# The softmax denominator of an attention tile, inverted on VectorE by a reciprocal instead of on ScalarE by Ln and Exp

### What is the reference?

```python
for g, (window, dilation) in enumerate(ATTN_GROUPS):      # (128, 1), (512, 4), (2048, 16)
    q = rmsnorm(qkv[:, :, g, 0], q_norm[g])
    k = rmsnorm(qkv[:, :, g, 1], k_norm[g])
    o, lse = dilated_window_attention(q, k, qkv[:, :, g, 2], window, dilation)
    outs.append(o)                                        # o = sum(p * v) / l,  lse = m + log(l)
    lses.append(lse)
wts = jax.nn.softmax(jnp.stack(lses), axis=0)
o = jnp.einsum("gbsh,gbshe->bshe", wts, jnp.stack(outs))
```

### Which lines change?

The inverse of l is computed in place by VectorE, at the head of `dve_fin`, ahead of the product that uses it. ScalarE's two activations and the wait for the sum of l leave `act_fin`. The result is signalled by the same semaphore `s_li`.

```diff
     def act_fin(self, e, n):
         if n >= 2:
             self.act_ao(e, n - 2)
-        l = self.lt[n % 2]
-        e.wait_ge(self.s_lt, n + 1)
-        e.activation(out=l[:, :], in_=l[:, :], func=AF.Ln).then_inc(self.s_ll, 1)
-        e.wait_ge(self.s_ll, n + 1)
-        e.activation(out=l[:, :], in_=l[:, :], func=AF.Exp, scale=-1.0).then_inc(self.s_li, 1)
...
     def dve_fin(self, e, n):
+        l = self.lt[n % 2]
+        e.wait_ge(self.s_lt, n + 1)
+        e.reciprocal(out=l[:, :], in_=l[:, :]).then_inc(self.s_li, 1)
         e.wait_ge(self.s_li, n + 1)
         e.wait_ge(self.s_ot, n + 1)
```

### Where does the old version spend its time?

How to read it: one execution, slowest core, us unless ns; L and a number is a source line. 1 busy time by engine, 2 the same in 40 slices (tenths; PEclk the granted TensorE clock), 3 DMA queues, 4 the chain that set the end, 5 groups by cost and what they waited for, 6 DMA issues and landing times. The chain is left out here.

```text
span 6555.3 us, 83587 instructions; the slowest of 8 cores (6487.5 to 6555.3 us)
## 1 busy us (share of the span) xinstructions
PE 5837.0 (89%) x28472; PEld 2712.4 (41%) x28472; DVE 1889.7 (29%) x2754; ACT 1744.4 (27%) x2298; POOL 1048.9 (16%) x1055
## 2 busy tenths in 40 slices
PE   6967897898979889997999999799998887999999
PEld 2333342343434333444444344444433554444444
DVE  2123121241232123323122331322233664122221
ACT  1112111631221127112112621211172554111110
POOL 6432333221211121112001010201100001011010
PEclk8888998999989999998999999899999999999999
DMA  7584564865433546324222432422234642333332
GB/s 228 184 246 154 179 218 162 242 198 154 155 109 113 160 138 191 113 71 148 78 77 98 144 122 84 148 70 76 95 116 162 257 187 93 129 126 103 111 102 84
DMA packets 407286, 921.45 MB, mean 141 GB/s; under 512 B 71264, under 2 KB 183904, under 8 KB 393440
## 3 DMA queue, kind: packets, MB, share of 16 engines
q1 hardware_dynamic: 295648, 781.87, 36.7%
q10 hardware_dynamic: 111232, 134.24, 5.8%
HBM read 675.83 MB, written 240.12 MB: 140 GB/s over the span
## 5 line engine op out<-in xcount | busy, mean ns | idle before, releaser
L582 PE MATMUL ps<-p_h,p_slotsA 128*128 128x512 bf16 x11008 | 2429.8, 385 | 97.5 <-DMA p_slotsA<-wA 59.8
L582 PEld LDWEIGHTS ps<-p_h,p_slotsA 128*128 128x128 bf16 x11008 | 1087.7, 99 | 1436.5 <-issue 219.8
L613 PE MATMUL ps<-p_G,p_slotsB 128*128 128x512 bf16 x5632 | 1239.3, 383 | 37.0 <-POOL p_slotsB L270 37.0
L970 DVE TENSOR_TENSOR p_G<-ps,p_sg 128x512 bf16<-128x512 f32 x704 | 484.0, 691 | 1951.9 <-PE ps L582 1861.3
L809 ACT ACTIVATE p_sg<-ps 128x512 f32<-128x512 f32 x704 | 416.8, 597 | 1963.7 <-PE ps L582 1905.2
L509 POOL TENSOR_TENSOR p_acc<-p_acc,p_sq 128x512 f32<-128x512 f32 x288 | 373.9, 1298 | 3475.9 <-ACT p_sq L495 3465.0
L613 PEld LDWEIGHTS ps<-p_G,p_slotsB 128*128 128x128 bf16 x5632 | 554.6, 99 | 716.1 <-issue 65.2
L691 PE MATMUL ps<-p_h,p_slotsA 128*128 128x512 bf16 x2048 | 494.0, 393 | 104.8 <-DVE p_G L1064 75.2
L992 DVE SCALAR_TENSOR_TENSOR p_xT<-ps,p_xT 128x512 f32<-128x512 f32 x256 | 177.0, 691 | 1132.2 <-PE ps L613 1132.2
L1064 DVE SCALAR_TENSOR_TENSOR p_G<-ps,cols_t,p_G 128x512 bf16<-128x512 f32 x384 | 270.4, 746 | 617.9 <-ACT p_G L886 579.7
L495 ACT ACTIVATE p_sq<-p_xT 128x512 f32<-128x512 f32 x336 | 209.9, 628 | 889.6 <-DVE p_xT L992 698.0
(11 more groups left out here) (96 smaller groups left out, 3619.9 us busy)
## 6 DMA issues: line engine op xcount, KB each, us to landing
p_slotsA<-wA SPq DMA_DIRECT2D x418, 512.0 KB, 3.8
p_stage<-wa SPq DMA_DIRECT2D x264, 352.0 KB, 7.0
p_slotsB<-wB SPq DMA_DIRECT2D x104, 704.0 KB, 5.1
wA<-p_slotsA SPq DMA_DIRECT2D x110, 512.0 KB, 6.9
p_stage<-wb SPq DMA_DIRECT2D x144, 352.0 KB, 6.3
qk_s<-p_G ACTq DMA_DIRECT2D x192, 256.0 KB, 2.7
p_stage<-wa SPq DMA_DIRECT2D x132, 320.0 KB, 5.8
p_tables<-dg_s SPq DMA_DIRECT2D x88, 288.0 KB, 7.1
```

The lines of the kernel that those rows point to most:

```text
L582: ins = e.matmul(o, units[-1][1][:, dc, half * 128:(half + 1) * 128], self.h[s][:, dc, :], start=(dc == 0), stop=(dc == DC - 1))
L613: ins = e.matmul(o, w[:, j, :], self.G[s][:, j, :], start=(j == 0), stop=(j == FC - 1))
L970: e.tensor_tensor(out=self.G[s][:, j, :], in0=self.bank(u), in1=self.sg[self.sgi[u] % 3][:, :], op=ALU.mult).then_inc(self.free(u)[0], 1)
```

### How fast was the old version?

| | |
|---|---|
| time, three runs | 6531.81, 7035.06, 7256.02 us (median 7035.06) |
| profiled execution: its time, span of its slowest core | 6556.84 us, 6555.3 us |
| busy over the span: TensorE, VectorE, ScalarE, GpSimd | 89%, 29%, 27%, 16% |
| attention with its 64 tiles, 5085 to 5487 us: span | 402 us |
| in it busy: TensorE, VectorE, ScalarE | 325.4, 247.8, 241.1 us |
| granted TensorE clock in it | 1.00 of full speed |
| Ln and Exp of `lt`, 64 each | 630 ns and 630 ns |

### What happened to the run time?

Run time went up by 2.3%.

| | before | changed |
|---|---|---|
| undisturbed runs, us | 6531.81, 6542.68 | 6687.34, 6691.98 |
| median of four runs each (6691.98 is a fifth), us | 6788.87 | 7098.34 |
| ratio changed / before, 95% interval | | 1.0233 [1.0189, 1.0277] |
| profiled execution's span, us | 6555.3 | 6685.8 |
| start of the first sum of o to start of the last product, median of cores, us | 400.0 | 554.2 |

What follows compares the result with a forecast made beforehand. The prediction took VectorE's queue, with a 3.4 us reciprocal, to set a round of 7.05 us: 2.18 more, times 64 about 140 us, less some 10, so 6532 + 130, about 6665 us, range 6500 to 6750.

Steps and rivals of the forecast that it cites:

- a loop: Attention tiles: a 4.87 us round through VectorE, ScalarE and TensorE, opened by taking 1.26 us of ScalarE steps out per tile.
- The new round: VectorE's queue per tile: 1.31 + 1.47 + 0.27 + 0.60 = 3.65 us plus the reciprocal, 7.05 us in all.
- five products: VectorE's reciprocal per tile: several passes for each element, assumed as long as five products, 3.4 us.
- The case named as the strongest against the forecast: VectorE's reciprocal streams as fast as a 0.69 us product, and the kernel's time is 6500 us.
- The break-even length: VectorE's round in the attention tiles: a reciprocal of 1.22 us would leave the round as long as before.
- 64 times 2.18 us: All 64 attention tiles: each round grows by 2.18 us to 7.05, about 140 us in all.
- some 10 that the start of each head absorbs: Starts of the heads in attention: they take some 10 us off the added 140 us.
- The level: Whole kernel: 6665 us, range 6500 to 6750, set beside the lowest of three times before, 6531.81.
- the estimate made from it: VectorE's reciprocal: repeat count of 8, one element per 0.96 GHz cycle, gives 4.3 us and a kernel time of 6720.

### Why was the prediction half right?

The main cause of the loss is the length of the reciprocal on VectorE, 3.35 us for a tile of 128x512 in fp32, 64 times in a queue that had far less spare time than that. A plain product of 0.69 us in the same place, with the same order and waits, brought the stretch from the first sum of o to the last product from 554.2 back to 371.5 us (400.0 before) and the kernel to 6515.66 us. A reciprocal added to the kernel before, with Ln and Exp left on ScalarE, made that stretch 564.2 us and the kernel 6699.28.

- The prediction read the kernel before as a loop (VectorE's sum of l, Ln, Exp, the next softmax Exp, TensorE's products, the next sum), which the change would open. That was right. With the inverse off ScalarE and a product in the reciprocal's place the round, from one sum of l to the next, fell from 4.87 to 4.36 us and the stretch by 28.5 us, where the prediction had 4.34 and 30. The kernel's time fell by 15 us only, to 6515.66, where it had 6500.
- The new round was put at the reciprocal plus 3.65 us, and it measured 7.00 less 3.35, which is 3.65. That the sum agrees is in part luck. The time from the sum of o to the next start was put at 1.47 us and is 1.32, and that from the product to the next sum at 0.60, which no row of the tile showed, and is 0.80.
- The reciprocal was taken at five products, 3.4 us, and is 3.35. The prediction called this an assumption, and no row bore on it: the agreement is luck. The case named as the strongest against the forecast, that it is as fast as a product, did not hold.
- The break-even length was put at 1.22 us. With the product, and with a reciprocal of half the columns that took 1.75 us and gave a stretch of 440.3 us, it comes out at 1.14.
- The term that was mis-sized is 64 times 2.18 us. The sum was 140, less some 10 that the start of each head absorbs, so 130 us; the stretch grew by 154. The 2.18 is the reciprocal of 3.4 less the 1.22 us that VectorE had free in a round, and it holds for 48 of the 64: the rounds inside the heads grew by about 100 us, where 48 x 2.18 is 105. The other 16, two at the end of each head, were priced at 35 us by it and cost 65 (57.9 at the seven changes of heads, 7.0 behind the last head). VectorE's queue was already full of copies there. Between a head's last sum of l and the next head's first the two reciprocals added 8.6 us, not two times 2.18: 7.2 us are their own length with the hand-overs, and VectorE's waits for TensorE in the copies grew from 0.88 to 2.60 us. With the last reciprocal of each head left out the stretch was 26.0 us shorter, 3.25 a head, nearly the instruction's full length. The start of a head did give back what was set down for it: its first interval has no reciprocal and took 3.51 us against 4.87, 11 us in eight heads.
- The forecast of slower over 2% (0.47) and of within 2% (0.50) were held about even, the second a little likelier, with 6665 us. The ratio is 1.0233 [1.0189, 1.0277], on the other side of the 2% line, though its interval reaches below it. With 154 us in place of 130 the same sum gives 6686 us, 2.4%.
- The level was the other step that failed. The point and the range of 6500 to 6750 us were laid around the lowest of three times before, 6531.81. That answers to 6687.34, which the range holds, but the median of the four runs of the changed kernel is 7098.34 and lies outside. The three times before, 6531.81, 7035.06 and 7256.02, had shown that spread, and a range for the median should have covered it.

The reciprocal took 3353 ns for 512 columns and 1753 ns for 256, 6.25 ns a column. The Trainium skill says in "VectorE: DVE Perf Modes", section "First, the fixed hardware budget", that the reciprocal is an iterative divide with a repeat count of 8, and the estimate made from it was 4.3 us. At the 0.96 GHz that the page gives, 6.25 ns are 6 cycles and not 8. The runs agree with the page in that a column takes several cycles; the price made from the count of 8 they do not bear out.

### What carries over to other kernels?

Before an inverse moves from ScalarE to VectorE, compare its length with the idle time of VectorE in the loop it enters: here 3.35 us of reciprocal stood against 1.26 us of Ln and Exp and a break-even of 1.14 us. Look for spare time place by place, not on average: VectorE was 62% busy in the stage (247.8 of 402 us), and between a head's 7th and 8th product, where the last reciprocal was put in, it had next to none. And a large new wait in a profile need not cost anything: 183.6 us of ScalarE's waiting vanished with the stores moved to another engine, and the stretch stayed at 554.8 us.

### What did the runs show of the hardware?

**The price of the reciprocal.** In fp32, from SBUF to SBUF, it is 3353 ns for 128x512 and 1753 ns for 128x256, which is 6.25 ns a column and 153 ns fixed on the line through the two. A product of 128x512 takes 0.69 us. The Trainium skill, "VectorE: DVE Perf Modes", section "⚠️ The TRN2 errata — SBUF-src ops pay a fixed extra latency per instruction", gives (N+151)/0.96 ns for an fp32 add of two tensors, 691 ns for N = 512. The 0.69 us of the product here agree. The fixed part of the reciprocal, 147 cycles at that clock, is close to the same 151.

**With the long instruction on VectorE, TensorE was granted a lower clock.** Windows of the stage, of the slowest core of each run: columns are window, length, busy time of TensorE, its weight loads, VectorE, ScalarE and GpSimd, then granted clock, DMA share and GB/s. The kernel before:

```profile
5085.00:5487.00 402.00, 325.37 (x3183) 225.65 (x3180) 247.81 (x304) 241.09 (x310) 0.00 (x0) 1.00 0.47 180
```

The changed kernel, the whole stage and two pieces of one change of heads:

```profile
5059.00:5617.00 558.00, 383.06 (x3178) 258.22 (x3176) 460.33 (x368) 169.10 (x182) 0.00 (x0) 0.84 0.35 130
```

```profile
5182.00:5185.00 3.00, 0.90 (x5) 0.64 (x6) 3.00 (x5) 0.14 (x1) 0.00 (x0) 0.50 1.04 289
5185.00:5188.00 3.00, 3.00 (x17) 1.96 (x16) 1.77 (x4) 0.81 (x1) 0.00 (x0) 0.61 0.96 388
```

With the reciprocal on half of the columns:

```profile
5049.00:5491.00 442.00, 336.91 (x3183) 231.19 (x3181) 356.73 (x368) 169.91 (x182) 0.00 (x0) 0.94 0.45 165
```

TensorE, which now waits for VectorE, was granted 0.84 of full speed in the stage instead of 1.00. At the change of heads it had been busy for 0.90 of 3 us, stood at 0.50 (the 1.2 GHz level), and was still mostly there in the next 3 us, busy throughout, before the end of which VectorE waited 1.23 us for it (the copy at 5187.57). With the half reciprocal the stage had 0.94.

What the lower clock costs there can be read inside one kernel. With the product in the reciprocal's place most changes of heads ran at 1.00 and some at 0.83, with the same instructions. Two of them on core 0:

```profile
5140.08:5158.49 18.41, 15.57 (x133) 11.00 (x132) 14.50 (x22) 8.10 (x10) 0.00 (x0) 1.00 0.99 351
5188.13:5208.45 20.32, 17.58 (x133) 11.84 (x132) 14.83 (x22) 8.09 (x10) 0.00 (x0) 0.83 0.97 344
```

And a copy in the second of them:

```profile
5197.28 0.69 DVE L1480 COPY p_og<-ps 128x512 f32<-128x512 f32 x1 [1.24 <-PE ps L1399]
```

The second is 1.9 us longer, and VectorE's wait of 1.24 us for TensorE stands in it and not in the first. Over all cores the nine changes at 0.83 took 20.2 to 20.4 us, the 46 at 1.00 took 18.4 to 18.7, and one at 0.91 took 18.8. In the changed kernel all 56 had 0.72 to 0.87, and most took about 26.2 us; the time does not follow the mean clock closely there, as those at 0.86 and 0.87 took from 24.1 to 26.1. An estimate from these rows: at 1.00 a change of heads with two full reciprocals would take 18.4 + 2 x 2.66 = 23.7 us, and it took 26.2, so the clock may hold 2.5 us of each, some 17 of the 154 us. No run held the clock and kept the reciprocals, so this share is not shown.
